# Four jobs of out-projection weights in flight: each weight slot's two halves serve two jobs

### Which function is being tuned?

```
for i in range(DEPTH):
    x = x + 0.5 * swiglu(rms_norm(x, ffn1_norm[i]), ffn1_w_gu[i], ffn1_w_down[i])
    hn = rms_norm(x, mix_norm[i])
    if i % 2 == 0:
        ...
        mixed = jnp.concatenate([ya, yb], axis=-1) @ even_w_out[j]
    else:
        ...
        mixed = yc @ fox_w_out[j]
    x = x + mixed
    x = x + 0.5 * swiglu(rms_norm(x, ffn2_norm[i]), ffn2_w_gu[i], ffn2_w_down[i])
    gate = jax.nn.sigmoid(rms_norm(x, ple_norm[i]) @ ple_w_gate[i])
    x = x + gate * (p[i] @ ple_w_proj[i])
return rms_norm(x, final_norm)
```

### What was edited?

The 8 jobs of an out-projection are written out in place of the loop. Jobs 0 and 1 use the lower halves of their slots, 2 and 3 the upper, 4 and 5 the lower, 6 and 7 the upper (`upper(j)`). The load of job j waits for the split of job j - 4 where there was j - 2. For jobs 2 and 3 in the even layer it also waits for the RWKV steps that read the scratch there. The upper halves count their landings on semaphores of their own (`w_loaded_upper`), and ScalarE adds 32 to `w_loaded` for each such job, so that the counts of later stages hold. ScalarE and VectorE split job j + 2 ahead of taking out job j's result, without a wait for `job_done`; the two jobs of the next stage that are split in the last two rounds keep their old place.

```
--- before.py
+++ after.py
@@ -309,6 +309,7 @@
         vecs_ready = sem("vecs_ready")
         vecs_loaded = sem("vecs_loaded")
         w_loaded = [sem(f"w_loaded{s}") for s in range(2)]
+        w_loaded_upper = [sem(f"w_loaded_upper{s}") for s in range(2)]
         w_hi_ready = sem("w_hi_ready")
         w_ready = sem("w_ready")
         job_done = sem("job_done")
@@ -657,14 +658,50 @@
             each_job(dve, st, job)
 
 
+        def out_jobs(st):
+
+            base, count = jobs.phases[st + "out"]
+            for j in range(count):
+                yield base + j, j, (base + j) % 2, jobs.of(base + j + 2)
+
+        def upper(j):
+
+            return j // 2 % 2
+
+        def out_tiles(j):
+
+            return slice(upper(j) * DT, (upper(j) + 1) * DT)
+
         def out_load(e, st, w_out):
             rows = w_out.rearrange("(k p) c -> p k c", p=P)
-
-            def job(n, j, slot, _):
-                e.wait_ge(w_ready, n - 1)
+            for n, j, slot, _ in out_jobs(st):
+                e.wait_ge(w_ready, n - 1 if j < 2 else n - 3)
+                if st.startswith("even") and j in (2, 3):
+                    due(e, ("gn_normed", "yz")[j - 2], 1, 1)
+                loaded = (w_loaded_upper if upper(j) else w_loaded)[slot]
                 for k in (0, DT // 2):
-                    load_tiles(e, n, slot, k, DT // 2, rows[:, k:k + DT // 2, ds(j * P, P)])
-            each_job(e, st + "out", job)
+                    first = upper(j) * DT + k
+                    e.dma_start(w_raw[slot][:, first:first + DT // 2],
+                                rows[:, k:k + DT // 2, j * P:(j + 1) * P]).then_inc(loaded, 16)
+
+        def out_split_hi(act, st, j):
+
+            n = jobs.phases[st + "out"][0] + j
+            slot = n % 2
+            if upper(j):
+                act.wait_ge(w_loaded_upper[slot], 32 * (2 * mixers[st] + j // 4 + 1))
+                act.sem_inc(w_loaded[slot], 32)
+            else:
+                act.wait_ge(w_loaded[slot], loads_due(n, slot))
+            nc.scalar.copy(w_hi[slot][:, out_tiles(j)], w_raw[slot][:, out_tiles(j)]).then_inc(w_hi_ready, 1)
+
+        def out_split_lo(dve, st, j):
+
+            n = jobs.phases[st + "out"][0] + j
+            slot = n % 2
+            dve.wait_ge(w_hi_ready, n + 1)
+            nc.vector.tensor_tensor(w_lo[slot][:, out_tiles(j)], w_raw[slot][:, out_tiles(j)],
+                                    w_hi[slot][:, out_tiles(j)].bitcast(F32), ALU.subtract).then_inc(w_ready, 1)
 
         OUT_BEGUN = {"even": 2 * RP - 2, "fox": PAIRS - 1}
 
@@ -686,35 +723,39 @@
         def out_tensor(pe, st):
             y0 = DT * mixers[st]
 
-            def job(n, j, slot, _):
-                begun = OUT_BEGUN[st[:-2]] if isinstance(j, int) and j < 2 else 0
+            for n, j, slot, _ in out_jobs(st):
+                begun = OUT_BEGUN[st[:-2]] if j < 2 else 0
                 if not begun:
                     pe.wait_ge(w_ready, n + 1)
                     pe.wait_ge(banks_free, n - 1)
-                product(out_bank_of(st, j, slot)[:], slot, 0, DT, y_hi, y_lo,
+                product(out_bank_of(st, j, slot)[:], slot, upper(j) * DT, DT, y_hi, y_lo,
                         (lambda k: pe.wait_ge(y_ready, y0 + k + 1)) if begun else None, begin=begun
                         ).then_inc(job_done, 1)
-            each_job(pe, st + "out", job, peel_first=True)
 
         def out_scalar(act, st):
-            def job(n, j, slot, ahead):
-                gain_hi(act, norms[st] + 1, j)
-                act.wait_ge(job_done, n + 1)
-                split_hi(act, n + 2, slot, ahead)
-            each_job(act, st + "out", job)
+            for n, j, slot, ahead in out_jobs(st):
+                if j + 2 < DT:
+                    out_split_hi(act, st, j + 2)
+                    gain_hi(act, norms[st] + 1, j)
+                else:
+                    gain_hi(act, norms[st] + 1, j)
+                    act.wait_ge(job_done, n + 1)
+                    split_hi(act, n + 2, slot, ahead)
 
         def out_vector(dve, st):
             norm = norms[st] + 1
 
-            def job(n, j, slot, ahead):
+            for n, j, slot, ahead in out_jobs(st):
+                if j + 2 < DT:
+                    out_split_lo(dve, st, j + 2)
                 dve.wait_ge(job_done, n + 1)
                 nc.vector.tensor_tensor(x[:, ds(j)], out_bank_of(st, j, slot)[:], x[:, ds(j)],
                                         ALU.add).then_inc(x_ready, 1)
                 dve.wait_ge(x_ready, j + (DT * norm + 1))
                 dve.sem_inc(banks_free, 1)
                 gain_lo(dve, norm, j)
-                split_lo(dve, n + 2, slot, ahead)
-            each_job(dve, st + "out", job, peel_first=True)
+                if j + 2 >= DT:
+                    split_lo(dve, n + 2, slot, ahead)
 
 
 
```

### What did one profiled run look like?

The page is one execution under the profiler, slowest core; times in us unless marked ns, Lnnn a source line. Parts: engine busy times, 40 slices in busy tenths (PEclk is TensorE's granted clock), DMA queues, the critical chain, the costliest instruction groups (busy, mean ns, idle before and its releaser), DMA issues.

```text
span 2247.2 us, 32251 instructions
## 1 busy us (share of the span) xinstructions
PE 2152.6 (96%) x12513; PEld 1749.7 (78%) x12513; DVE 1132.9 (50%) x1336; ACT 739.2 (33%) x955; POOL 359.1 (16%) x351
## 2 busy tenths in 40 slices
PE   6999999996959999999999999999999899999998
PEld 5888888775848788888887888887667688888887
DVE  5443445557675644334465443446666454424464
ACT  3332222433131333222254322223444343312234
POOL 4000003534130300000230000003333320000033
PEclk8999999998969999999999999999999999999999
DMA  4323323420000433332333323323322143343232
GB/s 132 94 80 108 103 82 96 111 59 28 4 1 3 122 105 87 95 107 80 92 108 95 93 85 109 105 66 103 100 80 65 57 131 96 86 117 94 69 92 83
DMA packets 364816, 192.29 MB, mean 86 GB/s; under 512 B 9394, under 2 KB 361764, under 8 KB 364724
## 3 DMA queue, kind: packets, MB, share of 16 engines
q1 hardware_dynamic: 362784, 185.10, 29.5%
q0 software_dynamic: 1712, 5.81, 0.8%
q10 hardware_dynamic: 228, 0.06, 0.0%
HBM read 188.81 MB, written 2.13 MB: 85 GB/s over the span
## 4 chain that ended last, share of the span: by engine, by line
PE 91%; DVE 4%; ACT 1%; POOL 1%; issue 1%; POOLq 0%; ACTq 0%; DVEq 0%
PE bank L417 24%; PE bank L418 24%; PE bank L419 24%; PE bank L1156 3%; PE bank L1657 2%; PE bank L1659 2%; PE bank L1658 2%; PE bank L769 2%; PE bank L771 2%; PE bank L770 2%; PE bank L1674 1%; PE bank L1693 1%; PE bank L1704 1%; POOL sq_sum L458 1%; DVE w_lo L407 1%
## 5 line engine op out<-in xcount | busy, mean ns | idle before, releaser
L417 PE MATMUL bank<-xn_hi,w_hi 128*128 128x512 f32 x1416 | 556.2, 393 | 13.4 <-DVE xn_lo L443 7.4
L418 PE MATMUL bank<-xn_hi,w_lo 128*128 128x512 f32 x1416 | 552.8, 390 | 0.0
L419 PE MATMUL bank<-xn_lo,w_hi 128*128 128x512 f32 x1416 | 552.7, 390 | 0.0
L402 ACT CAST w_hi<-w_raw 128x2048 fp32r<-128x2048 f32 (+3 forms) x211 | 336.3, 1594 | 623.3 <-PE bank L419 560.1
L407 DVE TENSOR_TENSOR w_lo<-w_raw,w_hi 128x2048 fp32r<-128x2048 f32 (+3 forms) x211 | 446.3, 2115 | 151.2 <-ACT w_hi L402 149.8
L417 PEld LDWEIGHTS bank<-xn_hi,w_hi 128*128 128x128 f32 x1416 | 267.1, 189 | 73.1 <-DVE xn_lo L443 9.3
L418 PEld LDWEIGHTS bank<-xn_hi,w_lo 128*128 128x128 f32 x1416 | 267.1, 189 | 56.4 <-issue 1.5
L419 PEld LDWEIGHTS bank<-xn_lo,w_hi 128*128 128x128 f32 x1416 | 266.9, 189 | 55.8
L419 PE MATMUL bank<-h_lo,w_hi 128*128 128x512 f32 x704 | 273.9, 389 | 0.0
L417 PE MATMUL bank<-h_hi,w_hi 128*128 128x512 f32 x704 | 273.9, 389 | 0.0
L418 PE MATMUL bank<-h_hi,w_lo 128*128 128x512 f32 x704 | 273.9, 389 | 0.0
(11 more groups left out here) (321 smaller groups left out, 2628.9 us busy)
## 6 DMA issues: line engine op xcount, KB each, us to landing
w_raw<-in_ffn_w_gu_dram SPq DMA_DIRECT2D x176, 512.0 KB, 4.9
w_raw<-in_ffn_w_down_dram SPq DMA_DIRECT2D x64, 384.0 KB, 3.9
w_raw<-in_ffn_w_down_dram SPq DMA_DIRECT2D x64, 320.0 KB, 3.7
w_raw<-in_even_w_in_dram SPq DMA_DIRECT2D x20, 512.0 KB, 4.6
w_raw<-in_ple_w_gate_dram SPq DMA_DIRECT2D x16, 512.0 KB, 3.8
w_raw<-in_fox_w_in_dram SPq DMA_DIRECT2D x16, 512.0 KB, 5.1
w_raw<-in_even_w_out_dram SPq DMA_DIRECT2D x16, 256.0 KB, 3.2
w_raw<-in_fox_w_in_dram SPq DMA_DIRECT2D x16, 256.0 KB, 4.0
```

Source lines behind the costliest of these rows:

```text
L402: nc.scalar.copy(w_hi[slot][:, 0:tiles], w_raw[slot][:, 0:tiles]).then_inc(w_hi_ready, 1)
L417: nc.tensor.matmul(dst, w[0], hi[:, k], start=k == 0, stop=False)
L418: nc.tensor.matmul(dst, w[1], hi[:, k], start=False, stop=False)
L419: last = nc.tensor.matmul(dst, w[0], lo[:, k], start=False, stop=k == tiles - 1)
```

### What were the times without the change?

| | us |
|---|---|
| median of 3 runs (2248.4 to 2248.91) | 2248.66 |
| the profiled execution | 2248.86 |
| its span on the core | 2247.2 |
| TensorE busy, matmuls | 2152.6 (96%) |
| VectorE busy | 1132.9 (50%) |
| ScalarE busy | 739.2 (33%) |
| GpSimd busy | 359.1 (16%) |
| mean granted TensorE clock | 0.98 of full speed |

### What was expected?

TensorE, busy 96% of the span, bounds the kernel, so only its idle or slow time can be won. Gains 2.8 + 2.7 + 1.6 = 7.1 us give 2241.7 us; 8-in-10 range 2240.4 to 2244.8.

### Did it help?

About level: a run takes 0.32% less time than it did.

The changed kernel takes 2241.28 us, median of 11 runs (2237.93 to 2243.63), against 2248.66 us for the kernel before (median of 11, 2246.83 to 2251.27): ratio 0.9968, 95% interval 0.9958 to 0.9977, or 7.4 us less. In microseconds the interval is 5.2 to 9.4, so the time alone says that the kernel is faster and not which of the forecast's terms came; that is read from the traces. The profiled execution took 2240.81 us with a span of 2239.2 us, 8.0 us under that of before.

The account below looks back on a forecast made before the run.

Parts of the forecast that it names:

- Even, 2.8 us: Even out-projection, ahead of job 2: load lands early enough for its split to be hidden, TensorE gains 2.8 us.
- Fox, 2.7 + 1.6 us: Fox out-projection: job 2 starts 2.7 us earlier, about 0.7 us of wait stays; no clock drop behind it, 1.6 us.
- The clock: Fox job 2: no drop expected after 0.7 us idle, gain 1.6 us; rival, drop stays or moves: 2243.2 us, chance 0.13.
- The burst: Even layer, job 2's load with six transfers behind: a transfer is delayed by what is ahead, not behind; no loss.
- the late load: Rival, even layer: job 2's load lands after 5 to 7 us, even part +1.3 to -0.7 us; chance 0.12.
- Loops written out, 0 us: Both out-projections: writing out the loops changes nothing on TensorE's path, 0 us.
- None is later: Jobs 3 to 7: each split has more cover than before and none is later; no wait, no gain.

Follow-up runs that it names:

- bank_apart: The change, but fox jobs 2 and 3 write PSUM banks of their own without waiting for jobs 0 and 1's results; ratio 0.9969 to the kernel before.
- even_only: The change in the even layer alone, the fox out-projection as in the kernel before; ratio 0.9989 to the kernel before.
- fox_only: The change in the fox layer alone, the even out-projection as in the kernel before; ratio 0.9976 to the kernel before.
- first_two: The change, but only jobs 2 and 3 split ahead, jobs 4 to 7 behind add and gain as before; ratio 0.9964 to the kernel before.
- load_late: The change, but job 2's load in the even layer waits for y_done instead of gn_normed; ratio 0.9983 to the kernel before.
- loads_45_first: The change, but even-layer loads of jobs 4 and 5 are issued ahead of those of jobs 2 and 3; ratio 0.9976 to the kernel before.
- best2: The change with loads_45_first and bank_apart, jobs 4 to 7 split ahead as in the change; ratio 0.9958 to the kernel before.
- unrolled_only: The kernel before with the loops of both out-projections written out and nothing else moved; ratio 0.9997 to the kernel before.
- best: The change with first_two, loads_45_first and bank_apart together; ratio 0.9970 to the kernel before.

### Why the prediction came out as it did

*The forecast*, 2241.7 us, against 2241.28. Its three terms were 2.8, 2.7 and 1.6 us, and the traces show each of them. That forecast and median agree within 0.4 us is in part luck, as the interval is 4 us wide. The low end of the range was put at 2240.4 as the forecast less a microsecond, which would be 2240.7.

*Even, 2.8 us.* The stage became 2.95 us shorter. Of that, 2.81 us is the gap beyond the usual pace, as forecast, and the remaining 0.14 is in the first matmuls behind the wait, which start up to 0.33 us apart in place of 0.23. The RWKV part ahead of it came 0.25 us later, which says nothing: that point lies at 719.8 to 724.3 us in the eleven traces. The terms held: the second half was issued at 725.4 (725.3 forecast) and landed 3.5 us later (3.2 forecast). ScalarE and VectorE did wait for it, 0.71 and 1.06 us, with 0.14 us to spare for TensorE. A landing after 4.4 us, which the forecast gave as the worst, would have cost most of a microsecond.

*Fox, 2.7 + 1.6 us.* The stage became 4.41 us shorter: the wait fell from 3.33 to 0.58 us (about 0.7 forecast), which is 2.75, and 1.66 are left for the clock. The remaining wait is released by the increment behind the add, as worked out. From the add's end to TensorE it took 0.21 us where I put 0.27 between 0.13 and 0.5. In bank_apart, without that wait for the add, it is gone.

*The clock.* All three kernels with a wait of 3.0 to 3.3 us ahead of fox job 2 have the low clock behind it, none of the eight with 0.6 us or less. The even stage's waits of 2.3 to 2.65 us never brought it. So the drop in this place hangs on this wait. Whether the wait would do it without the idle of 1.41 us that ends 1.65 us before it in every kernel was not tried. In TensorE: Matmul & The Clock Gate, Part 1, the Trainium skill says that the moment at which the clock changes varies from run to run. What these traces, one of each kernel, show is that behind one and the same wait a drop may come or not: the wait of 2.74 us at 1185 to 1192 is followed by a low clock in the traces of before, even_only, fox_only, first_two, load_late, loads_45_first, bank_apart and best2, and by none in the change, unrolled_only and best. From that wait to job 0's last k tile in the fox layer it is 583.1 to 583.2 us in the eight and 581.5 to 581.6 in the three. So this drop accounts for the 1.6 us between the two stages in the profiled pair. The scatter of the timed runs goes with the granted clock too: of the 23 runs of the kernel before that were timed with even_only, the three at a mean clock of 0.978 have a span of 2249.5 us on average, the two at 0.982 one of 2242.8. Where in these runs the clock was low is not on record. For drops elsewhere the forecast had no term, only a microsecond at the low end of the range.

*The burst.* That a transfer is delayed by what is ahead of it and not behind held for job 2 (3.1 and 3.5 us with six behind job 2's, 2.8 and 3.6 with two), and the late load, a rival at 0.12, did not come. In DMA: Bandwidth & Descriptors, the section on queues, rings and completion order, the Trainium skill says that completion need not be in order; here the eight landed in the order of their issue, at 728.1, 728.9, 729.8, 731.6, 732.3, 733.4, 734.1 and 735.2, and the loss that I drew from the rule did not come.

*Loops written out, 0 us: this step missed.* Taken as nothing on TensorE's path, from the rate at which TensorE gets its instructions alone; unrolled_only refutes it for the kernel before. 0.27 and 0.30 us of the two waits went with the loop form: 0.20 in each on ScalarE, ahead of `gain_hi`, the rest between `w_lo` and TensorE. It hardly touched the sum, as the forecast took the whole wait out of the path, and these 0.3 us with it.

*"None is later".* True of the splits, not of what stands behind them. The adds of jobs 1 to 4 run late on VectorE in both layers, job 1's behind job 3's split, the later ones since a round there takes 4.7 us beside GpSimd. Nobody waits for them in the change; best shows how little was left.

### What carries over to other kernels?

Where jobs alternate between two slots and the first ones are begun early, look at the third: its preparation waits for the first one's end and has no cover. If a slot has an unused half, give that half to it. When a preparation moves ahead of a result's removal on the same in-order engine, the removal may become the next wait, and a spare PSUM bank takes that away. Look at the granted clock behind a wait of TensorE before pricing it: where the clock is low there, removing the wait can give that back too, here 1.6 us on top of 2.75. Don't expect that part from another wait of nearly the same length. And compare stage lengths between fixed instructions, which here agree within 0.1 us where the timed runs of one kernel lie 4 to 8 us apart.

### What was not expected?

- A low clock, worth 1.6 us, behind the same 2.74 us wait in 8 of 11 traces and not in the other three.
- ScalarE's `gain_hi` in a hardware loop began 0.23 us after its releaser's end, the same one written out 0.03 us after.
- VectorE's `w_lo` of 128x1024 took 1.22 us with GpSimd idle and 2.31 us beside GpSimd's squares; the add of 128x512 out of PSUM took 0.68 us either way.
